# Three attention units under way, pool banks emptied by VectorE, value tiles in bank order, low-rank sigmoids behind an early table load

### What is the reference?

```python
proj = h @ w_in[l]
u_pool, q, k, v, p_rw, gate_logits = jnp.split(proj, IN_SPLITS, axis=-1)
b_pool = pool_mixer(u_pool, pool_w[l], pool_scale[l])   # windowed means, 4 groups of 128
b_da = diff_attention(q, k, v, lam, lambda_init, da_subln[l])
# a = softmax(s1) - lam * softmax(s2), then a @ v, then RMS norm over each head
b_rw = rwkv7_mixer(p_rw, ...)
# w_log from tanh(wl) @ w2, a = sigmoid(a0 + al @ a2)
up = jnp.einsum('blnc,ncd->blnd', branches, w_branch[l])
merged = jnp.sum(sigmoid(gate_logits) * up, axis=2)
x = x + merged @ w_out[l]
x = x + conv_glu_ffn(rms_norm(x, norm_ffn[l]), ffn_up[l], ffn_conv[l], ffn_down[l])
```

### What was edited?

Four parts. (1) The attention keeps three units under way: buffers go by `u % 3`, and TensorE runs scores of unit u, transposes of u-2, four pieces of the filling stream, and the value product of u-2, where it had two pieces ahead of the transposes and two behind. (2) The pool banks of the filling stream are emptied by VectorE in place of ScalarE, and the low parts of gate slabs 13 to 19 are made by VectorE in place of GpSimd. (3) The value projection takes its five tiles in an order that leaves the banks of the last q/k projection for last. (4) The low-rank tanh and sigmoids get their table loaded ahead of a wait, and the high part of a slab is made behind two pairs of sigmoids and no longer ahead of them. In the norms of the four heads, one call of the filling stream is moved behind the last head.

```diff
 def gate_pe(k, e, w, l, i):
-                     ("gate_pe", (l, i, 1)), lo="lo_pool")
+                     ("gate_pe", (l, i, 1)), lo="lo_dve" if 13 <= i < 20 else "lo_pool")
...
-                k.banks.emptied_by(6 + hi, 1, "pool_act", (l, g, "in", hi))
+                k.banks.emptied_by(6 + hi, 1, "pool_dve", (l, g, "in", hi))
...
-def fill_act(k, e, w, l, at):
+def fill_act(k, e, w, l, at, behind=None):
...
-        elif what == "pool_in":
...
-            e.copy(k.UU[i][:, 16 + a:16 + a + ln], k.PS[:, 6 + hi, 0:ln]).then_inc(*s["pool_act"].done((l, i, "in", hi)))
-        else:
...
-            e.activation(k.UU[i][:, 16 + a:16 + a + ln], k.PS[:, 6 + hi, 0:ln], ACT.Copy,
-                         scale=k.col("pool_scale", i, l)).then_inc(*s["pool_act"].done((l, i, "out", hi)))
+    if behind:
+        behind()
     high_parts(k, e, w, slabs + AHEAD - 1)
...
 def fill_dve(k, e, w, l, at):
...
+        if what == "pool_in":
+            w.wait_ge(*s["pool_pe"][l, g, "in", hi])
+            w.wait_ge(*s["pool_dve"][l, "zero"])
+            e.tensor_copy(k.UU[g][:, 16 + a:16 + a + ln], k.PS[:, 6 + hi, 0:ln]).then_inc(
+                *s["pool_dve"].done((l, g, "in", hi)))
+        elif what == "pool_out":
+            w.wait_ge(*s["pool_pe"][l, g, "out", hi])
+            w.wait_ge(*s["pool_dve"][l, g, "pooled"])
+            e.tensor_scalar(k.UU[g][:, 16 + a:16 + a + ln], k.PS[:, 6 + hi, 0:ln], k.col("pool_scale", g, l), None,
+                            MUL).then_inc(*s["pool_dve"].done((l, g, "out", hi)))
...
 def inputs_act(k, e, w, l):
...
         if i == 2:
+            e.preload_act_table_set("sigmoid_and_others")
+            k.both = False
             w.wait_ge(*V[l, "mixed", 0])
-            k.both = False
...
         if 3 <= i <= 4:
-            if i == 3:
-                high_parts(k, e, w, k.slabs.index["wa2", l] + AHEAD)
             for n in (2 * i - 6, 2 * i - 5):
...
+            if i == 3:
+                high_parts(k, e, w, k.slabs.index["wa2", l] + AHEAD)
...
+def value_tiles(k, l):
+    b = k.banks.at[l, "qk", 7]
+    return sorted(range(5), key=lambda j: b <= j < b + 2)
...
 def attention_pe(k, e, w, l, fill):
+    order = value_tiles(k, l)
...
-            for j, (t0, n) in enumerate(TILES):
+            for j in order:
+                t0, n = TILES[j]
...
-            ins = e.transpose(out, k.AB[u % 2][0:n, k0:k0 + kn], k.c("id")[0:n, 0:n])
+            ins = e.transpose(out, k.AB[u % 3][0:n, k0:k0 + kn], k.c("id")[0:n, 0:n])
...
-    for u in range(len(UNITS) + 1):
-        if u < len(UNITS):
-            scores(u)
-        if u:
-            fill(2 if u < len(UNITS) else 5)
-            turned(u - 1)
+    last = len(UNITS) - 1
+    for u in range(last + 1):
+        scores(u)
+        if u == 1:
             fill(2)
-            summed(u - 1)
+        if u >= 2:
+            turned(u - 2)
+            fill(4)
+            summed(u - 2)
+    for u in (last - 1, last):
+        fill(2)
+        turned(u)
+        fill(last + 1 - u)
+        summed(u)
     fill(4)
...
 def attention_act(k, e, w, l, fill):
...
-    for u in range(len(UNITS) + 1):
-        if u:
+    def emptied(u):
+        j, h = UNITS[u]
+        t0, n = TILES[j]
+
+        def copied():
+            w.wait_ge(*P[l, "summed", u])
+            e.copy(k.BD[:, h, t0:t0 + n], k.PS[:, 4, 0:n]).then_inc(*A.done((l, "bd", u)))
+
+        fill(copied)
+
+    last = len(UNITS) - 1
+    for u in range(last + 1):
+        if u >= 2:
+            turned(u - 2)
+        soft(u)
+        if u == 1:
             fill()
-            turned(u - 1)
-        if u < len(UNITS):
-            soft(u)
-        if u:
-            j, h = UNITS[u - 1]
-            t0, n = TILES[j]
-            fill()
-            w.wait_ge(*P[l, "summed", u - 1])
-            e.copy(k.BD[:, h, t0:t0 + n], k.PS[:, 4, 0:n]).then_inc(*A.done((l, "bd", u - 1)))
+        if u >= 2:
+            emptied(u - 2)
+    for u in (last - 1, last):
+        fill()
+        turned(u)
+        emptied(u)
...
         power_act(k, e, w, "att_act", (l, "subln", h), k.KN[:, h], k.pv(at[l, "subln", h]), 1.0 / 128, 1e-5)
-        fill()
+        if h != 2:
+            fill()
+    fill()
...
 def attention_dve(k, e, w, l, fill):
...
         e.tensor_scalar(sc[0:n, 6:8], mx, -0.125, None, MUL).then_inc(*step("shift"))
+        if u >= 3:
+            fill()
         w.wait_ge(*A[l, "exp", u])
...
-    for u in range(len(UNITS) + 1):
-        if u:
+    for u in range(len(UNITS)):
+        soft(u)
+        if u == 1:
             fill()
-        if u < len(UNITS):
-            soft(u)
-        if u:
-            fill()
-    fill()
+    for u in range(6):
+        fill()
```

More of the change, by code:

```diff
@@ L578, in pool_out_pe @@
         k.fill[l].events.append(("pool_out", g, hi))
-        k.banks.emptied_by(6 + hi, 1, "pool_act", (l, g, "out", hi))
+        k.banks.emptied_by(6 + hi, 1, "pool_dve", (l, g, "out", hi))
         yield True
@@ L616, in fill_act @@
                 e.dma_start(k.gates[24 * l + i], st).then_inc(*s[f"gate_out{i % 2}"].done((l, i)))
-        elif what == "pool_in":
-            w.wait_ge(*s["pool_pe"][l, i, "in", hi])
-            w.wait_ge(*s["pool_dve"][l, "zero"])
-            e.copy(k.UU[i][:, 16 + a:16 + a + ln], k.PS[:, 6 + hi, 0:ln]).then_inc(*s["pool_act"].done((l, i, "in", hi)))
-        else:
-            w.wait_ge(*s["pool_pe"][l, i, "out", hi])
-            w.wait_ge(*s["pool_dve"][l, i, "pooled"])
-            e.activation(k.UU[i][:, 16 + a:16 + a + ln], k.PS[:, 6 + hi, 0:ln], ACT.Copy,
-                         scale=k.col("pool_scale", i, l)).then_inc(*s["pool_act"].done((l, i, "out", hi)))
+    if behind:
+        behind()
     high_parts(k, e, w, slabs + AHEAD - 1)
@@ L635, in fill_dve @@
         k.fill_at["dve"] += 1
+        a, ln = HALVES[T][hi]
+        if what == "pool_in":
[8 more added lines that the diff above has]
+                            MUL).then_inc(*s["pool_dve"].done((l, g, "out", hi)))
         if what != "pool_in" or hi == 0:
             continue
-        u, src, t = k.UU[g], k.UU[g], s["pool_act"][l, g, "in", 1]
+        u, src, t = k.UU[g], k.UU[g], s["pool_dve"][l, g, "in", 1]
         if g >= 2:
-            w.wait_ge(*s["pool_act"][l, g - 2, "out", 1])
+            w.wait_ge(*s["pool_dve"][l, g - 2, "out", 1])
         for i in range(g + 1):
@@ L1382, in attention_pe @@
             sl = k.slabs.use(("v", l, half, kh), [("w_in", (l,), 4 * kh, 4, 1536 + half * 256, 256)],
-                             ("att_pe", (l, "v", half, kh, 4)))
+                             ("att_pe", (l, "v", half, kh, order[-1])))
             w.wait_ge(*k.ready(sl))
             wv = k.views(sl)[0]
-            for j, (t0, n) in enumerate(TILES):
+            for j in order:
+                t0, n = TILES[j]
                 if kh == 0:
@@ L1431, in summed @@
         w.wait_ge(*A[l, "at", u])
-        w.wait_ge(*A[l, "v", 1, 3])
-        w.wait_ge(*V[l, "v", 1, 4])
+        w.wait_ge(*A[l, "v", 1, [j for j in order if j % 2][-1]])
+        w.wait_ge(*V[l, "v", 1, [j for j in order if j % 2 == 0][-1]])
         for kt in range(j + 1):
@@ L1477, in attention_act @@
             high_parts(k, e, w, k.slabs.index["v", l, half, kh] + AHEAD)
-        for j in (1, 3):
+        for j in (j for j in value_tiles(k, l) if j % 2):
             n = TILES[j][1]
@@ L1498, in soft @@
         t0, n = TILES[j]
-        nk, i = t0 + n, u % 2
+        nk, i = t0 + n, u % 3
         b, nb = score_banks(u)
@@ L1503, in soft @@
         sc = k.SC[:, 16 * i:16 * i + 16]
-        if u >= 2:
-            w.wait_ge(*V[l, "ab", u - 2])
+        if u >= 3:
+            w.wait_ge(*V[l, "ab", u - 3])
         w.wait_ge(*V[l, "shift", u])
@@ L1576, in attention_dve @@
             low_parts(k, e, w, "lo_dve", k.slabs.index["v", l, half, kh] + AHEAD)
-        for j in (0, 2, 4):
+        for j in (j for j in value_tiles(k, l) if j % 2 == 0):
             n = TILES[j][1]
@@ L1616, in soft @@
             *step("second"))
-        if u >= 2:
-            w.wait_ge(*P[l, "turned", u - 2])
+        if u >= 3:
+            w.wait_ge(*P[l, "turned", u - 3])
         w.wait_ge(*V[l, "second", u])
@@ L1656, in attention_pool @@
         e.tensor_tensor(k.Qf[:, m] if m < 4 else raw, raw, k.c("cos"), MUL).then_inc(*s["att_pool"].done((l, "cos", m)))
-    for u in range(2 * len(UNITS) + 13):
+    for u in range(len(UNITS) + 16):
         fill()
@@ L1730, in merge_act @@
     for q in range(4):
-        w.wait_ge(*s["pool_act"][l, q, "out", 1])
+        w.wait_ge(*s["pool_dve"][l, q, "out", 1])
         e.copy(k.branch(0, q)[0], k.UU[q][:, 16:544]).then_inc(*s["part_act"].done((l, 0, q)))
@@ L3748, in follow, with fill @@
     at = 0
-    def fill():
+    def fill(*behind):
         nonlocal at
-        step(k, e, w, l, at)
+        step(k, e, w, l, at, *behind)
         at += 1
@@ L3903 @@
```

(8 more changed lines are left out.)

### Where does the old version spend its time?

The page is one execution under the profiler, slowest core; times in us unless marked ns, Lnnn a source line. Parts: engine busy times, 40 slices in busy tenths (PEclk is TensorE's granted clock), DMA queues, the critical chain, the costliest instruction groups (busy, mean ns, idle before and its releaser), DMA issues.

```text
span 2701.2 us, 55911 instructions
## 1 busy us (share of the span) xinstructions
PE 2646.8 (98%) x24551; PEld 2419.1 (90%) x24551; DVE 1803.7 (67%) x2828; ACT 1134.5 (42%) x1844; POOL 290.2 (11%) x175
## 2 busy tenths in 40 slices
PE   8999999999999999999999999999999999999998
PEld 8988998999999999988898899999987788878886
DVE  7744336556888746934335555888836998887887
ACT  6323334624333324423324634333323355466664
POOL 1211122130000000311122221000000000010001
PEclk9999999999999999999999999999999999999999
DMA  4211322364333343211222253333332322399996
GB/s 150 75 42 35 99 91 65 106 200 153 128 132 127 133 136 112 87 50 35 78 87 84 73 192 122 118 128 138 125 106 75 110 79 106 143 388 387 393 393 246
DMA packets 114203, 373.19 MB, mean 138 GB/s; under 512 B 13072, under 2 KB 14240, under 8 KB 113568
## 3 DMA queue, kind: packets, MB, share of 16 engines
q1 hardware_dynamic: 88848, 303.97, 32.3%
q10 hardware_dynamic: 18592, 41.92, 4.4%
q0 software_dynamic: 6512, 23.62, 2.3%
HBM read 336.44 MB, written 31.94 MB: 136 GB/s over the span
## 4 chain that ended last, share of the span: by engine, by line
PE 85%; DVE 9%; ACT 4%; DMA 1%; issue 1%; POOL 0%; DVEq 0%; ACTq 0%; SPq 0%; POOLq 0%
PE PS L316 83%; DVE ARENA L1218 1%; DVE HR L482 1%; DVE ARENA L846 0%; ACT ARENA L408 0%; PE PS L3273 0%; PE PS L1425 0%; DVE RINGR L311 0%; DVE ARENA L848 0%; DVE H L492 0%; DMA RING<-wts 0%; DVE ARENA L813 0%; ACT ARENA L410 0%; DVE ARENA L815 0%; DVE WR L3262 0%
## 5 line engine op out<-in xcount | busy, mean ns | idle before, releaser
L316 PE MATMUL PS<-HR,HIGHR 128*128 128x264 f32 (+1 forms) x2976 | 845.8, 284 | 0.0
L316 PEld LDWEIGHTS PS<-HR,HIGHR 128*128 128x128 f32 x2976 | 561.8, 189 | 0.8
L316 PE MATMUL PS<-XR,HIGHR 128*128 128x264 f32 (+2 forms) x1760 | 546.7, 311 | 6.8 <-ACT STAGE L612 5.3
L300 ACT CAST HIGHR<-RING 128x1024 fp32r<-128x1024 f32 (+2 forms) x340 | 330.6, 977 | 289.0 <-DMA RING<-wts 109.4
L316 PE MATMUL PS<-XR,RINGR 128*128 128x264 f32 (+1 forms) x1568 | 446.1, 284 | 0.0
L316 PE MATMUL PS<-HH,HIGHR 128*128 128x264 f32 (+2 forms) x1472 | 422.5, 287 | 1.4 <-DVE RINGR L311 1.4
L316 PE MATMUL PS<-HH,RINGR 128*128 128x264 f32 (+2 forms) x1472 | 421.5, 286 | 0.0
L311 DVE TENSOR_TENSOR RINGR<-RING,HIGHR 128x1024 fp32r<-128x1024 f32 (+2 forms) x272 | 308.2, 1138 | 117.1 <-ACT HIGHR L300 117.0
L316 PEld LDWEIGHTS PS<-XR,HIGHR 128*128 128x128 f32 x1760 | 332.5, 189 | 40.5 <-issue 20.2
L316 PE MATMUL PS<-ARENA 64*64 64x64 f32 (+10 forms) x7946 | 296.7, 240 | 11.4 <-DVE ARENA L1218 2.9
L316 PEld LDWEIGHTS PS<-XR,RINGR 128*128 128x128 f32 x1568 | 297.1, 189 | 0.0
(11 more groups left out here) (445 smaller groups left out, 5090.2 us busy)
## 6 DMA issues: line engine op xcount, KB each, us to landing
RING<-wts SPq DMA_DIRECT2D x324, 512.0 KB, 3.6
ARENA<-wmoe SPq DMA_DIRECT2D x204, 512.0 KB, 6.9
RING<-wts SPq DMA_DIRECT2D x52, 256.0 KB, 3.1
gates<-STAGE ACTq DMA_DIRECT2D x48, 264.0 KB, 4.3
ARENA<-gates ACTq DMA_DIRECT2D x48, 264.0 KB, 2.9
ys<-RING ACTq DMA_DIRECT2D x16, 512.0 KB, 6.9
RING<-wts SPq DMA_DIRECT2D x16, 384.0 KB, 3.1
ys<-STAGE POOLq DMA_DIRECT2D x8, 512.0 KB, 6.1
```

The lines of the kernel that those rows point to most:

```text
L300: e.copy(k.highR[:, hs, 0:n], k.ring[:, i % NRING, 0:n]).then_inc(*k.s["hi"].done(i))
L316: return e.matmul(out, lhsT, rhs, start=start, stop=stop, skip_group_check=True)
```

### What were the times without the change?

| What | Value |
|---|---|
| median of 3 runs | 2702.24 us (2700.55 to 2708.22) |
| profiled execution: its own time / its span | 2703.13 us / 2701.2 us |
| TensorE busy | 2646.8 us (98%), granted clock 0.997 |
| VectorE / ScalarE / GpSimd busy | 67% / 42% / 11% |
| chain that ended last | TensorE 85%, VectorE 9%, ScalarE 4% |
| low part of a weight slab, VectorE / GpSimd | 1.138 us / 2.473 us |
| high part of a weight slab, ScalarE | 0.977 us |
| TensorE, VectorE, ScalarE busy from 430 to 460 us (attention, first layer) | 30.00, 19.52, 14.48 us |

### Did it help?

The kernel now needs 1.0% more time.

The changed kernel takes 2731.55 us (median, 2728.08 to 2732.97) against 2702.95 us for the kernel before, measured beside it: a ratio of 1.0104, 95% interval 1.0091 to 1.0117. It is 1% slower, some 28 us.

The account below looks back on a forecast made before the run. TensorE, busy 98% of the span at full clock, was taken to bound the kernel. Gains of 7.4 us from waits and 3.5 us in the stream, less 2 us of new waits, gave 9 us: 2693 us, range 2686 to 2701 us.

Parts of the forecast that it names:

- What the small waits would give: Short TensorE waits for low-rank sigmoids, last q/k copy, first attention transpose and tail gate tanh: removing them gains 7.4 us.
- waiting for the low-rank sigmoids: Low-rank products, both layers: early table load and later cast should remove nearly all of TensorE's 3.1 us wait.
- the last q/k copy: Value projection: tiles that leave the last q/k copy's two banks for last should hide its 1.7 us cost.
- The first transpose: Start of the attention: it waited 1.4 us for VectorE; a third unit under way gives it another round.
- The gate wait in the tail: Attention tail: TensorE stood 1.17 us a layer for a gate tanh behind two table loads; half counted, 1.2 us.
- What fewer changes between projection and attention matmuls would give: Filling stream: projection entered once per unit, not twice, 2.9 us over both layers, perhaps as much on leaving; counted 3.5 us.
- New waits for banks or weights: VectorE gets pool copies and seven low parts a layer; a few new waits may return 2 us.
- about 60% busy there: VectorE's estimated busy share where it gets the added work, stated beside the 2 us allowance for new waits.
- strongest way to no gain: Attention tail: VectorE's in-order rsqrt waits delay emptying pool banks; two per layer reaching TensorE cost 12 us, about 2705 us.

### Why was the prediction wrong?

The forecast was 2693 us, 9 us faster; the kernel became 28 us slower. The main cause is the order of VectorE's work in the tail of the attention, the stretch from a layer's last transpose to its first merged activation: VectorE makes the windowed means of a pool group ahead of the copies that take the last group's product out of TensorE's PSUM banks. TensorE waited 23.7 us for these copies, and 28.2 us with those of the pool projections. The terms of the forecast one by one:

- **What the small waits would give, 7.4 us: right wait by wait, too high in the sum.** The forecast expected an early table load and a later cast to free TensorE of 3.1 us of waiting for the low-rank sigmoids; that wait is gone from the trace. The wait of 1.7 us for the last q/k copy is gone, though the exponential of lambda now holds TensorE for 0.9 us at the end of the same stretch. The first transpose waits 0.2 us and not 1.4 us, though transposes now wait 1.2 us for ScalarE to copy the value product of an earlier unit out of their bank, and value products 0.9 us for its copies of the transposes. The gate wait in the tail is gone from both layers, 2.3 us where the forecast counted 1.2 us. In the trace the old waits give 8.3 us and the new ones beside them take 3.0 us, so some 5 us are left.
- **What fewer changes between projection and attention matmuls would give, 3.5 us: about right.** In the attention units TensorE's busy time fell from 99.4 to 96.6 us in layer 1. Ten matmuls fewer lie in that stretch, about 1.2 us at 0.12 us each; the other 1.6 us (1.5 us in layer 2), worked out so, is the saving, an estimate. New waits of 1.0 us a layer (0.6 us for the copy of a value product, 0.4 us for that of a pool projection) took part of it back.
- **New waits for banks or weights, 2 us: this is the step that failed.** They came to 28.2 us, all of them waits for VectorE to empty a pool bank. The forecast priced VectorE's new work by its busy share, "about 60% busy there", and so allowed only a few new waits. VectorE had room: in the tail it is busy 37 of 80 us. What counts is what stands ahead of each copy in its program. VectorE takes the pool pieces in TensorE's order, the projection of group g+1 ahead of the product of group g, and makes the windowed means of group g+1, 3.2 to 4.0 us, in between. ScalarE, which emptied the banks before, had no such work.
- **The forecast's strongest way to no gain named the engine, the place and in-order execution, but the wrong instruction ahead, and half the size.** It saw VectorE held by its wait for the rsqrt of each head, and priced that at 12 us, for a time of 2705 us. With the means moved behind the copies, only a head's scaling stayed ahead of one copy and TensorE waited 1.8 us for it. The scaling took 2.10 us and not 0.76 us, as a GpSimd instruction ran beside it; it did not wait for the rsqrt. That remainder, with the other small waits on VectorE, was 8.7 us over the kernel in which ScalarE empties the banks; how it divides was not tried. The place of the means was about three quarters of the loss.
- **No term for the clock.** The forecast counted waits alone. Behind each wait of about 4 us for a product's copy the mean granted clock was 0.52 to 0.57 over the next 3.4 to 6.5 us: most of that time at 1.2 GHz in place of 2.4 GHz. In the tail of layer 1 that made the same 445 matmuls take 65.4 us and not 59.7 us, so 5.7 us on top of 12.7 us of waiting; layer 2 gave 5.9 us on top of 12.7 us. Together 37.0 us, against the kernel with ScalarE emptying the banks, from trace to trace.

That the pool banks are emptied by VectorE behind its windowed means is shown from both sides: with the pool banks alone given back to ScalarE the changed kernel took 2694.48 us, 0.19% under the kernel before (0.09% to 0.28%); with only this move made in the kernel before, it took 2745.05 us, 1.69% over. With the means put behind the copies and the copies left on VectorE it took 2703.17 us. From the ratios, the move costs the changed kernel 1.23%, about 33 us, and the remaining parts of the change give 0.19%, about 5 us. The terms for those parts had added up to 11 us before the allowance for new waits; single traces show 10 us (2701.2 and 2691.0 us), the medians 5 us. A single trace says little here: the kernel before with only the bank move, which is the same program as the kernel before up to the attention, reached its first transpose at 384.6 us and not at 386.7 us. Which of the remaining parts gives what was not tried in runs.

Of the clock the Trainium skill ("TensorE: Matmul & The Clock Gate", section "HAM oscillation — how this bites in real kernels") states that idle gaps between groups of matmuls throttle the clock, and that the extra time is the throttled time times one half at half rate. By the windows of layer 1's tail, a mean clock of 0.89 over 80.2 us makes about 17.6 us at half rate, so up to 8.8 us by that rule, an estimate. Part of that time lay inside the waits, where it slowed nothing. Behind the three waits TensorE was busy for 3.4, 4.2 and 6.5 us at mean clocks of 0.52, 0.55 and 0.57, which is 12.6 us at half rate and 6.3 us by the rule, also an estimate. The traces show 5.7 us against the kernel with ScalarE emptying the banks, so they agree with the rule when only the busy time is counted.

### What carries over to other kernels?

Before work is moved to an engine that "has room", write down what stands ahead of each moved instruction in that engine's program, and for whom the instruction frees a buffer; a busy share of 46% says nothing on a wait of 4 us. An instruction that empties a PSUM bank for a full TensorE should not stand behind a chain of long operations that nobody waits for yet: here putting the chain behind it, with no instruction changed, was worth 24 us. And a wait of about 4 us of a busy TensorE costs more than its length: here 12.7 us of added idle time in a tail brought 5.7 us of slower matmuls with it.

### What did the runs show of the hardware?

The clock. After the wait of 4.27 us the matmuls started 0.22 us apart in place of 0.12 us. The windows view of the changed kernel around the third such wait of layer 1, the wait and then the stretch behind it:

```profile
535.00:538.50 3.50, 0.00 (x0) 0.03 (x1) 3.36 (x8) 0.00 (x0) 0.00 (x0) 0.82 0.44 126
538.50:545.00 6.50, 6.50 (x33) 6.50 (x34) 0.86 (x2) 0.39 (x1) 0.00 (x0) 0.57 0.01 3
```

The clock begins to fall within this wait and stays low while TensorE is already busy again: 33 matmuls in 6.5 us, or 0.20 us each. In the first wait it was still 1.00 on the mean, and fell behind it. With the pool banks emptied by ScalarE, the longest wait in this tail was 1.0 us, and the mean clock of the tail was 1.00. With the means behind the copies on VectorE it was 0.97: behind the first wait of 1.80 us the clock was 0.71 over 2.4 us and 0.75 over the next 4.0 us, behind a later wait of 1.81 us it stayed at 1.00. So a wait of under 2 us can already lower the clock, and the length of the wait alone does not decide it.

VectorE beside GpSimd. A windowed-mean addition of two SBUF operands takes about 0.73 us (three in 2.19 us in the next group; 0.71 us is the median of all 20), but the first one of group 1 took 2.0 us. GpSimd was making a low part at the time:

```profile
493.67 2.36 POOL L311 TENSOR_TENSOR RINGR<-RING,HIGHR 128x1024 fp32r<-128x1024 f32 x1 [5.07 <-ACT HIGHR L300]
```

The GpSimd instruction ends at 496.03 us and the addition at 496.60 us. The two additions took 2.74 us together, some 1.3 us more than two undisturbed ones. Later in the same tail it happens to the low part of a head, 0.7 us when nothing runs beside it:

```profile
529.51 2.39 POOL L311 TENSOR_TENSOR RINGR<-RING,HIGHR 128x1024 fp32r<-128x1024 f32 x1 [15.17 <-ACT HIGHR L300]
530.00 2.47 DVE L1673 TENSOR_TENSOR BL<-ARENA,BH 128x528 fp32r<-128x528 f32 x1 [3.00 <-ACT BH L1574]
```

Again VectorE ends 0.57 us behind GpSimd, and so it is in the two further pairs of this tail and for the scaling of a head that took 2.10 us with the means behind the copies (0.56 to 0.57 us each). VectorE seems to stand until the GpSimd instruction is over, and then to run. So 1.3 us of the first long wait is this overlap and not the means themselves; beside the means of the third wait no GpSimd instruction ran. The waits of about 1.8 us that were left with the means behind the copies both came behind such a stretched VectorE instruction, so most of that remainder may be this overlap; no run tried it. The Trainium skill ("GPSIMD Engine Reference", section "1. Specifications") states that GpSimd's SBUF interfaces are shared with VectorE and that they contend when a VectorE instruction has two SBUF inputs; the trace agrees for these pairs, and no run here separates it.
